# Down stage by seven half products: operands prepared inside the last up pairs, the last step's sums on VectorE, another order of the last pass

**Trace summary.** How to read it: one execution, slowest core, us unless ns; L and a number is a source line. 1 busy time by engine, 2 the same in 40 slices (tenths; PEclk the granted TensorE clock), 3 DMA queues, 4 the chain that set the end, 5 groups by cost and what they waited for, 6 DMA issues and landing times.

```text
span 2108.4 us, 32524 instructions
## 1 busy us (share of the span) xinstructions
PE 2064.6 (98%) x11724; PEld 1731.0 (82%) x11724; DVE 1424.6 (68%) x2266; ACT 1023.7 (49%) x1667; POOL 419.9 (20%) x410
## 2 busy tenths in 40 slices
PE   9999999999999999999999999999999999999998
PEld 8889888777988888878877898888778889888777
DVE  6665555889366555599788655555997666555798
ACT  5754333447335433356656653333564754333455
POOL 1511212460000121210035402112300520211300
PEclk9999999999999999999999999999999999999999
DMA  7223233344431333235421113223454132222353
GB/s 282 69 93 126 95 99 99 109 150 150 141 128 53 100 100 99 95 125 180 158 70 44 61 61 112 92 94 99 140 170 156 66 101 70 91 91 97 100 179 111
DMA packets 66714, 234.85 MB, mean 111 GB/s; under 512 B 7424, under 2 KB 11648, under 8 KB 66224
## 3 DMA queue, kind: packets, MB, share of 16 engines
q1 hardware_dynamic: 58752, 213.10, 30.7%
q10 hardware_dynamic: 7856, 20.34, 2.8%
HBM read 231.26 MB, written 6.34 MB: 113 GB/s over the span
## 4 chain that ended last, share of the span: by engine, by line
PE 85%; DVE 9%; POOL 2%; ACT 1%; issue 1%; DMA 1%; SPq 0%; DVEq 0%; ACTq 0%
PE ps L1842 17%; PE ps L1844 17%; PE ps L1843 17%; PE ps L2025 6%; PE ps L2359 3%; PE ps L2361 3%; PE ps L2360 3%; DVE w_lo L1248 3%; POOL act L686 2%; PE ps L1914 2%; PE ps L1870 2%; PE ps L1872 2%; PE ps L1871 2%; PE ps L1886 1%; PE ps L1888 1%; PE ps L1887 1%
## 5 line engine op out<-in xcount | busy, mean ns | idle before, releaser
L1842 PE MATMUL ps<-h_hi,w_hi 128*128 128x512 f32 (+1 forms) x1552 | 606.8, 391 | 0.0
L1843 PE MATMUL ps<-h_lo,w_hi 128*128 128x512 f32 (+1 forms) x1552 | 603.4, 389 | 0.0
L1844 PE MATMUL ps<-h_hi,w_lo 128*128 128x512 f32 (+1 forms) x1552 | 603.4, 389 | 0.0
L1643 DVE SCALAR_TENSOR_TENSOR work<-ps,conv_sb,work 128x511 f32<-128x511 f32 (+1 forms) x352 | 247.4, 745 | 413.0 <-ACT work L1098 412.9
L1248 DVE TENSOR_TENSOR w_lo<-raw,w_hi 128x1024 fp32r<-128x1024 f32 x356 | 439.3, 1238 | 40.4 <-ACT w_hi L735 39.5
L735 ACT ACTIVATE w_hi<-raw 128x1024 fp32r<-128x1024 f32 x368 | 384.9, 1051 | 143.1 <-DVE raw L1694 87.0
L1098 ACT ACTIVATE work<-ps,conv_sb 128x512 f32<-128x512 f32 x176 | 137.1, 779 | 518.0 <-PE ps L1844 488.8
L1842 PEld LDWEIGHTS ps<-h_hi,w_hi 128*128 128x128 f32 x1552 | 291.5, 188 | 62.9 <-issue 4.0
L1844 PEld LDWEIGHTS ps<-h_hi,w_lo 128*128 128x128 f32 x1552 | 291.4, 188 | 59.8
L1843 PEld LDWEIGHTS ps<-h_lo,w_hi 128*128 128x128 f32 x1552 | 291.6, 188 | 58.7
L686 POOL TENSOR_TENSOR bias<-act 128x256 f32<-128x256 f32 x40 | 68.5, 1712 | 995.5 <-DVE act L1648 995.5
(11 more groups left out here) (258 smaller groups left out, 3073.9 us busy)
## 6 DMA issues: line engine op xcount, KB each, us to landing
raw<-slabs SPq DMA_DIRECT2D x368, 512.0 KB, 3.4
bias<-slabs SPq DMA_DIRECT2D x16, 512.0 KB, 6.4
act<-slabs SPq DMA_DIRECT2D x12, 512.0 KB, 5.8
bias_dram<-bias_rows ACTq DMA_DIRECT2D x2, 2048.0 KB, 13.0
g_post<-gains ACTq DMA_DIRECT2D x8, 512.0 KB, 4.1
bias<-bias_dram ACTq DMA_DIRECT2D x2, 2048.0 KB, 9.7
g_pre<-gains ACTq DMA_DIRECT2D x7, 512.0 KB, 5.1
x<-x_in SPq DMA_DIRECT2D x4, 512.0 KB, 7.6
```

The lines of the kernel that those rows point to most:

```text
L1643: ve.scalar_tensor_tensor(y, ps[:, 2 * par + e, 0:SEQ - sh], conv_sb[:, L, t, tap:tap + 1], y, ALU.mult, ALU.add).then_inc(done, 1)
L1842: pe.matmul(ps[:, bank, cols], hi, h_hi[:, k, cols], start=k == 0, stop=False)
L1843: pe.matmul(ps[:, bank, cols], hi, h_lo[:, k, cols], start=False, stop=False)
L1844: last = pe.matmul(ps[:, bank, cols], lo, h_hi[:, k, cols], start=False, stop=k == KT - 1)
```

**Timings so far.**

- median of 3 runs: 2106.25 us (2103.73 to 2107.99)
- profiled execution, whole: 2110.14 us
- its span, first to last instruction: 2108.4 us
- mean granted clock of PE: 0.993
- PE busy: 2064.6 us, 98%
- DVE busy: 1424.6 us, 68%
- ACT busy: 1023.7 us, 49%
- POOL busy: 419.9 us, 20%

**Task.**

```python
def conv_ffn(x, w_up, conv_w, conv_b, w_down):
    h = x @ w_up
    ...
    gate, val = jnp.split(h, 2, axis=-1)
    return (jax.nn.silu(gate) * val) @ w_down

def reference(...):
    for i in range(DEPTH):
        h = rms_norm(x, pre_mix)
        ...
        x = x + rms_norm(m, post_mix)
        x = x + rms_norm(conv_ffn(rms_norm(x, pre_ffn), *ffns[i]), post_ffn)
```

**Patch.** The number of matmuls stays. Four things change.

1. ACT and DVE make `operand(0)`, `operand(1)`, the first eight s1 parts and the slabs DOWN+2 and DOWN+3 inside or between the last three pairs of the up stage. The s1 parts get a place of their own in `work` and in place in `bias`. The last pair is taken apart (`tap`, `silu`, `taps`, `gate`), so that `operand(1)` and slab DOWN+3 stand before the last gate product.
2. POOL makes the sums of steps 0 to 9 only. Those of step 10 are made by DVE (four, semaphore `s_last`) and ACT (the copy) at the start of the down stage.
3. Six pa parts (`PA_RING = 6`) are made in the second pass, between the `t1` of DVE and ACT; those of steps 6 to 10 stay in the third.
4. In the third pass the last two steps, not four, are split by halves; the second transposes stand after step 7; the early slabs and the norm's stages stand in another order; in `norms_and` after a down stage the transposes of tiles 2 and 3 stand before the third and fourth product. The last layer has an order of its own, with the stores on ACT's queue.

The core of the diff, with ACT's order for items 1 and 2, then DVE's, then PE's:

```diff
+        S1_AHEAD, PA_RING = 8, 6
         def s1_parts(j):
-            q = (4 + j) % KT
+            if j < S1_AHEAD:
+                start = 3 * SEQ + HALF * j
+                return work_r[:, 2 + j // 4, HALF * (j % 4):HALF * (j % 4 + 1)], \
+                    bias_r.rearrange("p h s -> p (h s)")[:, start:start + HALF]
+            q = 4 + j - S1_AHEAD
             return h_hi[:, q, 0:HALF], h_lo[:, q, 0:HALF]
         def pa_parts(j):
-            q = 2 * (j % 4)
-            return h_hi[:, q:q + 2, HALF:SEQ], h_lo[:, q:q + 2, HALF:SEQ]
+            r = j % PA_RING
+            if r < 4:
+                return h_hi[:, 2 * r:2 * r + 2, HALF:SEQ], h_lo[:, 2 * r:2 * r + 2, HALF:SEQ]
+            return (part[:, r - 4, :].rearrange("p (a b) -> p a b", a=2) for part in (a_hi, a_lo))
...
-            return work[:, 2, SEQ * i:SEQ * (i + 1)]
+            return act[:, 5 + 2 * i, :]
...
         def d_place(i):
-            return work[:, 3, SEQ * i:SEQ * (i + 1)]
+            return act[:, 17 + 2 * i, :]
...
         def u3_place(i):
-            return work[:, 0, SEQ * i:SEQ * (i + 1)]
+            return act[:, 13 + 2 * i, :]
...
             def down_sums(L):
-                for j in range(STEPS):
+                for j in range(STEPS - 1):
                     a21, a11, a22, a12 = quarters(j)
                     s1, kept, s4 = s1_place(j), pa_place(j)[:, 0:HALF], pa_place(j)[:, HALF:SEQ]
-                    done = 5 * (STEPS * L + j)
+                    done = 5 * ((STEPS - 1) * L + j)
                     pool.wait_ge(gated, FFT * L + 2 * j + 2)
-                    if j == STEPS - 1:
...
+                with sc.Fori(1, end - 1) as i:
                     for c in range(2):
                         pair(c, i)
-                pair(0, FFT // 2 - 1)
+                pair(0, end - 1)
                 operand(L, 0)
-                pair(1, FFT // 2 - 1)
+                s1(L, 0)
+                s1(L, 1)
+                pair(1, end - 1)
+                s1(L, 2)
+                s1(L, 3)
+                pair(0, end)
+                s1(L, 4)
+                s1(L, 5)
+                tap(1, end, 0)
+                split_hi(DOWN[L] + 2)
+                s1(L, 6)
+                s1(L, 7)
+                tap(1, end, 1)
+                operand(L, 1)
+                split_hi(DOWN[L] + 3)
+                silu(1, end)
...
+                def pa(j):
+                    sc.wait_ge(w_used, second_slot(L, j - PA_RING) + 1 if j >= PA_RING else n0 + FFT)
+                    if j == STEPS - 1:
+                        sc.wait_ge(s_last, 4 * L + 4)
+                    hi, _ = pa_parts(j)
+                    sc.activation(hi, pa_place(j).rearrange("p (a b) -> p a b", a=2), ACT.Copy).then_inc(pa_hi, 1)
...
-                      .then_inc(pa_hi, 1)
-                operand(L, 1)
                 operand(L, 2)
                 operand(L, 3)
+                sc.wait_ge(gated, FFT * (L + 1))
+                sc.activation(pa_place(STEPS - 1)[:, 0:HALF], quarters(STEPS - 1)[3], ACT.Copy).then_inc(kept_last, 1)
                 split_hi(n0 + 4)
                 split_hi(n0 + 5)
...
+                    root_post(1)
                     store(0)
-                second(6)
-                if pre:
-                    root_pre(1)
-                else:
+                    second(5)
                     store(1)
-                for j in range(7, STEPS):
-                    second(j)
-                if not pre:
+                    for j in range(6, STEPS):
+                        second(j)
+                        pa(j)
                     root_post(2)
...
-                pair(1, FFT // 2 - 2)
+                pair(0, end - 1)
+                operand(L, 0)
+                s1(L, 0)
+                s1(L, 1)
                 sums(L, 0)
                 next_sum(L, 0)
                 last_sum(L, 0)
-                pair(0, FFT // 2 - 1)
+                pair(1, end - 1)
+                s1(L, 2)
                 sums(L, 1)
-                operand(L, 0)
+                s1(L, 3)
                 next_sum(L, 1)
                 last_sum(L, 1)
-                pair(1, FFT // 2 - 1)
+                pair(0, end)
+                s1(L, 4)
+                s1(L, 5)
+                split_lo(DOWN[L] + 2)
+                s1(L, 6)
                 sums(L, 2)
+                s1(L, 7)
+                next_sum(L, 2)
+                last_sum(L, 2)
+                taps(1, end)
+                operand(L, 1)
+                split_lo(DOWN[L] + 3)
...
-                next_sum(L, 2)
+                a21, a11, a22, a12 = quarters(STEPS - 1)
+                kept, s4 = pa_place(STEPS - 1)[:, 0:HALF], pa_place(STEPS - 1)[:, HALF:SEQ]
+                ve.wait_ge(gated, FFT * (L + 1))
+                ve.tensor_tensor(s1_place(STEPS - 1), a21, a22, ALU.add).then_inc(s_last, 1)
                 operand(L, 2)
-                last_sum(L, 2)
+                ve.wait_ge(s_last, 4 * L + 1)
+                ve.tensor_tensor(a21, a11, a21, ALU.subtract).then_inc(s_last, 1)
                 operand(L, 3)
+                ve.wait_ge(kept_last, L + 1)
+                ve.tensor_tensor(a12, s1_place(STEPS - 1), a11, ALU.subtract).then_inc(s_last, 1)
                 for j in range(3, STEPS):
                     split_lo(n0 + 2 * j - 2)
...
+                    pa(j)
+                t1(STEPS - 1)
                 second(0)
                 second(1)
                 c12(0)
...
                 second(4)
-                if pre:
-                    norm(0)
+                if k == 2 * DEPTH:
+                    y(1)
+                    second(5)
+                    add(1)
+                    for j in range(6, STEPS):
+                        second(j)
+                        pa(j)
+                    y(2)
+                    add(2)
+                    last_tile()
+                    return
+                norm(0)
                 y(1)
                 second(5)
                 add(1)
                 second(6)
-                if pre:
-                    norm(1)
-                for j in range(7, STEPS):
-                    second(j)
-                if not pre:
-                    y(2)
-                    add(2)
-                    last_tile()
-                    return
+                pa(6)
+                norm(1)
+                second(7)
+                pa(7)
+                split_early(n)
+                second(8)
+                pa(8)
                 lo(0)
+                second(9)
+                pa(9)
+                second(10)
+                pa(10)
                 lo(1)
-                split_early(n)
+                split_early(n + 1)
+                split_early(n + 2)
                 y(2)
                 add(2)
-                split_early(n + 1)
-                norm(2)
-                split_early(n + 2)
-                y(3)
-                add(3)
-                split_early(n + 3)
-                lo(2)
-                norm(3)
+                if KINDS[L + 1] == 2:
+                    split_early(n + 3)
+                    norm(2)
...
                         if g == half == 0:
                             pe.wait_ge(h_made, TT * k + (1 if kinds[0] and e == 0 else 2))
-                        if half == 0 and e == 1 and k > 0:
+                        if half == 0 and e == 1 and k % 2:
                             transposes(k, 2 + g)
+                        if half == 0 and g == 1 and k > 0 and k % 2 == 0:
...
-                last = STEPS - RING
+                last = STEPS - 2
...
                     if j == 5 and k < 2 * DEPTH:
                         transposes(k, 0)
+                    if j == 7 and k < 2 * DEPTH:
+                        transposes(k, 1)
                 for j in range(last, STEPS):
                     second_arrived(j)
                     p2(j, 0)
```

More of the change, by code:

```diff
@@ L1087, in ffn_up, with tap @@
             def ffn_up(L, n0):
-                def pair(c, i=0):
-                    par = c % 2
-                    n = 4 * i + (n0 + 2 * c)
-                    for e in range(2):
-                        sc.wait_ge(w_used, n + e + 1)
-                        if not e and not (isinstance(i, int) and i == 0):
-                            sc.wait_ge(gated, 2 * i + (FFT * L + c - 1))
-                        sc.wait_ge(consts_in, 16 * EXTRA)
-                        t = 4 * i + (2 * c + e)
-                        sc.activation(work[:, par, e * SEQ:(e + 1) * SEQ], ps[:, 2 * par + e, :], ACT.Identity,
-                                      bias=conv_sb[:, L, t, 3:4], scale=conv_sb[:, L, t, 2:3]).then_inc(tap2, 1)
+                def tap(c, i, e):
+                    n = 4 * i + (n0 + 2 * c)
+                    sc.wait_ge(w_used, n + e + 1)
+                    if not e and not (isinstance(i, int) and i == 0):
+                        sc.wait_ge(gated, 2 * i + (FFT * L + c - 1))
+                    sc.wait_ge(consts_in, 16 * EXTRA)
+                    t = 4 * i + (2 * c + e)
```

(51 more changed lines are left out.)

94 lines of the change are left out of this document (62 added, 32 removed).

**Forecast.** PE was busy for 2064.6 of 2108.4 us, with DVE lacking slack in the first pass. Gains of 22.1, 7.8 and 3.6 less 2.7 gave 30.8: span 2077.6, profiled 2079.3, less 3.3, forecast 2076; range 2065 to 2091.

**Outcome.** The kernel now needs 0.75% less time.

| | before | changed |
|---|---|---|
| median, measured side by side | 2106.39 us (4 runs, 2103.73 to 2107.99) | 2090.31 us (4 runs, 2089.00 to 2094.57) |
| ratio of the times | | 0.9925 (0.9908 to 0.9941) |
| profiled execution, whole | 2110.14 us | 2094.57 us |
| its span | 2108.4 us | 2092.8 us |

A forecast was written before the change was run, and what follows sets the result against it.

The forecast's parts named there:

- the lateness in the first pass: DVE's block around the last up pairs: ends about 0.9 us later than without the moved work, range 0 to 2.5.
- Its sign of being wrong: In the new trace, taps ending much later than 3.5 us after PE's start on the down stage would disprove the forecast.
- The formula behind it: First pass: tap end plus 6.2 us of DVE work, then 5.81 per step; step 9 starts at about 52.0 us.
- first passes, four: First pass of the four down stages: 62.9 us in every layer, 251.6 together, a gain of 22.1.
- third passes, four: Third pass of the down stages: 2.2 us won in each of layers 0 to 2, 1.2 in layer 3, sum 7.8.
- behind the stages, and the rest: After the down stages: 7.2 us of waits and slow clock removed, 4.1 of new gaps; gain 3.6, ends 0 and 7.2.
- tail: End of the kernel: tile 2 is done 2.7 us later against PE's end, so the tail grows by 2.7.
- second passes: Second pass of the down stages: about 1.3 us more DVE work fits in 15 us, cost 0; without cover 1.3 a layer.
- (a): First pass: DVE's steps run nearer to PE's, about 60.5 us a pass, 10 us less over four layers, 2066; chance 0.13.
- (b): More lateness, second-pass cost and clock falls return about 5 us each, 15 together: 2081 to 2091; chance 0.22.
- (c): First pass: the start's gap goes but DVE's pace returns it wholly, 2102 to 2110 us; chance 0.03.
- (d): First pass: short PE waits make the clock fall, 1.6 us each; 20 falls eat the gain; chance 0.05.

The follow-up runs named there:

- e1_no_raw: Changed kernel, but the weight sums of steps 0 to 2 read x instead of raw slabs and wait for no DMA; 2080.5 us, ratio 0.9862.
- e2_tap_first: Changed kernel with the next pair's first tap ahead of the sums of steps 0 to 2 and their last sum behind the other taps; 2080.55 us, ratio 0.9867.
- e5_tail: Changed kernel with four steps, not two, of the last layer's third pass split by halves, as before the change; 2089.77 us, ratio 0.9918.
- e8_best: Changed kernel with the edits of e2_tap_first and e5_tail together; 2080.19 us, ratio 0.9873.
- e7_both: e1_no_raw with, in addition, the last of the four weight sums cut to 8 columns from step 3 on; 2068.92 us, ratio 0.9814.

**Why the prediction was right or wrong.**

**The step that failed** is the lateness in the first pass: "I take 0.9 us of lateness in all, with 0 and 2.5 as ends." The last taps end 7.2 us after PE's start, not 3.0 + 0.9, so the lateness was 4.2 us, outside both ends. The prediction had named slab DOWN+5's DMA, whose start hangs on DVE's split of DOWN+1, but put no duration on it, and it laid the wait on the last of the four sums, where the second already reads that slab. The trace before had what was needed: between 380 and 402 us the slabs landed 3.2 to 4.3 us after their issue, and the new order gives 2.7 us of cover. It also counted the wait only once, where it happens at each of three pairs, and it worked out only when `operand(1)` would be ready, not who waits for the taps themselves: PE, at 4.1 us, only 0.2 after the forecast's own date of 3.9. Its sign of being wrong, taps that end much later than 3.5 us after PE's start, is what the trace shows.

**The formula behind it held.** With the measured 7.2 in place of 3.9, step 9 would start at 52.0 + 3.3 = 55.3; it starts at 457.45 - 401.95 = 55.5. In e1_no_raw the taps end at 3.7, so 51.8, and 451.63 - 399.66 = 52.0 is measured. PE lost 3.06 + 1.7 us at the start of layer 0 (wait and slow clock), but the pass is only 3.6 us longer than forecast, because DVE sets its end and used PE's loss to catch up.

**The other terms**, forecast and measured in us:

| term | forecast | measured |
|---|---|---|
| first passes, four | 251.6, gain 22.1 | 265.1, gain 8.6 (e1 253.2, e2 252.5) |
| third passes, four | gain 7.8 | gain 7.5 |
| behind the stages, and the rest | gain 3.6 | gain 3.9 |
| tail | loss 2.7 | loss 2.4 |
| second passes | 0 | 0 (14.96 in each layer) |
| ahead of layer 0's down stage | not in the sum | loss 2.0 |
| sum | 30.8 | 15.6 |

The gap in the third pass is in layer 0 alone, 1.2 us for slab 4; layers 1 and 2 have 31.7 and 31.9, under the forecast of 32.3. The 2.0 us ahead of layer 0's down stage are no effect of the order: e5_tail, like the changed kernel up to there, came to it at 399.53 and not 401.95; e2_tap_first and e8_best, alike up to there, at 399.58 and 401.93. Behind the stages the gaps ahead of tile 2's transposes came as forecast: 1.1 to 1.9 forecast, 1.2 in layer 0 and 2.1 in layer 1 (the next layers' first products):

```profile
524.14 1.09 PE L2024 MATMUL ps<-ident,work 128*128 128x128 f32 x8 [1.23 <-DVE work L1351]
...
1022.32 1.09 PE L2024 MATMUL ps<-ident,work 128*128 128x128 f32 x8 [2.09 <-DVE work L1351]
```

From the profiled 2079.3 the forecast took off 3.3 for the medians; measured were 4.3 (2094.57 - 2090.31). The miss of 14.3 in the median is the 13.5 of the first passes and the 2.0 ahead of them, less this 1.0 and small things.

**The rivals.** (a) *The pace doesn't bind*: refuted, e7_both makes 60.4 of 63 by cutting DVE's work alone. (b) *Half comes back*: its range held the result, but by another way. The second pass paid nothing, the clock did not fall in this trace at the gaps that stay behind the stages, and the lateness was beyond its end. So it is in part luck that the whole range held, by 0.7 us (2090.3 against 2091). (c) *No effect*: refuted, though it comes true without item 2. (d) *Slower through the clock*: refuted for short waits. In e1_no_raw DVE sets PE's pace from step 1 on, with some 0.37 us lost in each step, and the granted clock of the window is 1.00. In the changed kernel it fell after one wait of 2.2 to 3.1 us per layer.

**Item 2** was the better-founded part: worth 6 to 8 us alone, and the condition for all the rest. None of POOL's sums for the down stages takes over 2 us now, where before one took 46.44:

```profile
386.14 1.99 POOL L698 TENSOR_TENSOR bias<-act 128x256 f32<-128x256 f32 x1 [18.29 <-DVE act L1716]
```

The prediction took this standstill to be in one layer of four. The trace before has a second one, in layer 2:

```profile
1488.27 15.03 POOL L686 TENSOR_TENSOR act<-act 128x256 f32<-128x256 f32 x1 [15.23 <-DVE act L1648]
```

**What to carry to other kernels.**

When work is moved earlier in one engine's written order, look up for each moved instruction what it reads by DMA, when that transfer can be issued at the earliest, and whether issue to landing (here 3.2 to 4.4 us) fits into the work between. If not, put what releases another engine (here the taps, which free PSUM banks) ahead of it: that order alone was worth 12 us more (ratio 0.9867 against 0.9925). And count a GpSimd operation beside a VectorE stream without pauses as one that may not finish before the stream has a gap.
